# Attention projections: three 256-column products turned into one of 512 and one of 256, with the halves added on VectorE

## What was changed

The high and low parts of `h` now lie side by side in one tile, so that for queries and keys one product takes the high weights against 512 moving columns (high and low `h`), and a second of 256 columns adds low weights by high `h`. For values the weights' two parts are the 512 moving columns. High by high and the cross term end in two halves of a bank, and a slice now takes two banks (4 and 5, or 6 and 7) where it took one. ScalarE copies the first half as before, and VectorE then adds the second half to `qkv` (with the queries' factor). Since the low parts of `h` now share units 4 and 5 with the high ones, the third raw slice buffer moves to where `h` was, and its first load waits for the end of layer 0's experts. The modulation sums from 16 on move to bank 2 or 3, where the transposed probabilities go, and are taken after those have been read.

```diff
-        hTlo = in_weights("h_transposed_low", 4, [P, KD, T], F32R)
-        hThi = nc.alloc_sbuf_tensor_at("h_transposed_high", [P, KD, T], F32R, offset=at_hT)
+        hparts = in_weights("h_transposed_parts", 4, [P, 2, KD, T], F32R)
+        hThi, hTlo = hparts[:, 0], hparts[:, 1]
+        raw_extra = nc.alloc_sbuf_tensor_at("slice_raw", [P, KD, BCOL], F32, offset=at_hT)
...
-            return 3 if n == ADA_SLICES - 1 else 5 if n >= 16 else (6, 7, 4, 5)[n - 12] if n >= 12 else 6 + n % 2
+            return 3 if n >= 17 else 2 if n == 16 else (6, 7, 4, 5)[n - 12] if n >= 12 else 6 + n % 2
...
-        RAW_UNITS = (9, 10, 5, 8)
+        RAW_UNITS = (9, 10, None, 8)
...
+        def proj_banks(n):
+
+            return slice(4 + 2 * (n % 2), 6 + 2 * (n % 2))
...
-            return (17 + h // 2 if h < 10 else 22) if h % 2 and 3 <= h <= 9 or h == 10 else None
+            return 17 + h // 2 if h % 2 == 0 and 2 <= h <= 10 else ADA_SLICES - 1 if h == HEADS - 2 else None
...
-            sp.wait_ge(ada_mm, 9)
+            sp.wait_ge(y_ready, 4 * TT)
+            sp.wait_ge(y_read, 2 * TT + 1)
             load_slice(2)
-            sp.wait_ge(y_ready, 4 * TT)
             sp.dma_start(distT[:, :, :], a["dist"].rearrange("p (t n) -> p t n", t=TT)).then_inc(dist_in, 16)
...
-                nc.scalar.activation(qkv[:, hb % 2, j // 3, j % 3], PS[:, 6 + n % 2, :], ACT.Copy,
-                                     scale=HD ** -0.5 if j % 3 == 0 else 1.0).then_inc(proj_copied, 1)
+                nc.scalar.activation(qkv[:, hb % 2, j // 3, j % 3].rearrange("p (c t) -> p c t", c=2), PS[:, proj_banks(n), 0:T], ACT.Copy,
+                                     scale=HD ** -0.5 if is_query(n) else 1.0).then_inc(proj_high, 1)
...
-            for n in range(1, 12):
-                slice_low(n)
-                if n in (3, 4):
-                    gemv(16, n - 3)
-                if n == 7:
+            def projected(n):
+
+                hb, j = n // 9, n % 9
+                dve.wait_ge(proj_high, n + 1)
+                at = qkv[:, hb % 2, j // 3, j % 3].rearrange("p (c t) -> p c t", c=2)
+                V.scalar_tensor_tensor(at, PS[:, proj_banks(n), T:2 * T], HD ** -0.5 if is_query(n) else 1.0, at,
+                                       ALU.mult, ALU.add).then_inc(proj_copied, 1)
+
+            slice_low(1)
+            slice_low(2)
+            for n in range(9):
+                projected(n)
+                if n in (1, 2):
+                    gemv(16, n - 1)
+                if n == 5:
                     ada_final(16)
-                if n in (7, 8):
-                    gemv(17, n - 7)
+                if n in (5, 6):
+                    gemv(17, n - 5)
+                slice_low(n + 3)
             ada_final(17)
...
                 early = h < HEADS - 1 and not scores_late(h)
+                for n in before:
+                    projected(n)
                 if early:
                     head_scores(h + 1)
-                if (n := sum_of_head(h)) is not None:
-                    ada_final(n)
                 dve.wait_ge(t_mm, h + 1)
                 copy(pT[:, 1], PS[:, 3, :]).then_inc(pT_dve, 1)
...
-                if h == HEADS - 2:
-                    ada_final(ADA_SLICES - 1)
+                for n in after:
+                    projected(n)
+                if (n := sum_of_head(h)) is not None:
+                    ada_final(n)
                 dve.wait_ge(o_mm, h + 1)
...
-                        def parts(ph, pw):
-                            h, cols = (hThi, hTlo)[ph], slice(c * P, (c + 1) * P)
-                            return (w[:, pw, k, cols], h[:, k, :]) if j % 3 < 2 else (h[:, k, cols], w[:, pw, k, :])
-                        last = three(PS[:, 6 + n % 2, c * T:(c + 1) * T], parts, k == 0, k == KD - 1)
+                        cols = slice(c * P, (c + 1) * P)
+                        both = PS[:, proj_banks(n).start + c, :]
+                        if j % 3 < 2:
+                            mm(both, w[:, 0, k, cols], hparts[:, :, k, :], start=k == 0, stop=False)
+                            last = mm(both[:, 0:T], w[:, 1, k, cols], hThi[:, k, :], start=False, stop=k == KD - 1)
+                        else:
+                            mm(both, hThi[:, k, cols], w[:, :, k, :], start=k == 0, stop=False)
+                            last = mm(both[:, 0:T], hTlo[:, k, cols], w[:, 0, k, :], start=False, stop=k == KD - 1)
                 last.then_inc(proj_mm, 1)
...
-                n = sum_of_head(h)
-                if n is not None:
-                    ada_sum(n)
                 if h < HEADS - 1 and not scores_late(h):
                     scores(h + 1)
+                if h == 0:
+                    pe.wait_ge(sum_read, 18)
                 if h:
                     pe.wait_ge(pT_act, h)
                     pe.wait_ge(pT_dve, h)
                     pe.wait_ge(o_ready, h)
-                if h == HEADS - 1:
-                    pe.wait_ge(sum_read, ADA_SLICES)
+                    if sum_of_head(h - 1) is not None:
+                        pe.wait_ge(sum_read, sum_of_head(h - 1) + 1)
...
                 pe.wait_ge(pT_act, h + 1)
                 pe.wait_ge(pT_dve, h + 1)
-                if h == HEADS - 2:
-                    ada_sum(ADA_SLICES - 1)
+                if sum_of_head(h) is not None:
+                    ada_sum(sum_of_head(h))
```

More of the change, by code:

```diff
@@ L298, in build, with is_query @@
         RAW = 4
-        RAW_UNITS = (9, 10, 5, 8)
+        RAW_UNITS = (9, 10, None, 8)
         SLICES = 9 * BATCHES + 4
         def slice_w(n):
+            if RAW_UNITS[n % RAW] is None:
+                return raw_extra[:, :, :]
             return units(RAW_UNITS[n % RAW], 1).rearrange("p (k n) -> p k n", k=KD)
+        def proj_banks(n):
+            return slice(4 + 2 * (n % 2), 6 + 2 * (n % 2))
+        def is_query(n):
+            return n < 9 * BATCHES and n % 9 % 3 == 0
         x_in, cols_in, const_in = sem("x_in"), sem("cols_in"), sem("const_in")
@@ L333, in build @@
         dist_in = sem("dist_in")
-        proj_mm, proj_copied = sem("proj_mm"), sem("proj_copied")
+        proj_mm, proj_high, proj_copied = sem("proj_mm"), sem("proj_high"), sem("proj_copied")
         s_mm, s_biased, max_ready, p_exp, t_mm = sem("s_mm"), sem("s_biased"), sem("max_ready"), sem("p_exp"), sem("p_T_mm")
@@ L568, in load_slice @@
                     src = a["attn_w_out"][n - 9 * BATCHES]
-                sp.dma_start(units(RAW_UNITS[n % RAW], 1), src).then_inc(raw_in[n % RAW], 16)
+                sp.dma_start(slice_w(n), src.rearrange("p (k n) -> p k n", k=KD)).then_inc(raw_in[n % RAW], 16)
             GEMV_LOADS = (9, 13, 19, 24, 28, 33, 39)
@@ L1684, in _ @@
                     if c == 0:
-                        pe.wait_ge(sum_read, ADA_SLICES - 1)
                         pe.wait_ge(proj_copied, 9 * BATCHES)
```

## The program it belongs to

```python
cs = jax.nn.silu(c)
for i in range(DEPTH):                                   # DEPTH = 2
    mod = (cs @ ada_w[i] + ada_b[i])[:, None, :]
    sh1, sc1, g1, sh2, sc2, g2 = jnp.split(mod, 6, axis=-1)
    hm = x * (1.0 + sc1) + sh1
    y = multiscale_pool_mixer(hm, ...) if i % 2 == 0 else dilated_attention_mixer(hm, attn_w_in[j], attn_w_out[j])
    x = layer_norm(ALPHA * x + (1.0 + g1) * y, ln1_g[i], ln1_b[i])
    hf = x * (1.0 + sc2) + sh2
    y = moe_ffn(hf, ...)
    x = layer_norm(ALPHA * x + (1.0 + g2) * y, ln2_g[i], ln2_b[i])

def dilated_attention_mixer(h, w_in, w_out):
    qkv = (h @ w_in).reshape(b, s, 3, 3, 16, 64)         # groups, q/k/v, heads, head size
    ...                                                  # per group: scores, bias by distance, softmax
    return mixed.reshape(b, s, D_MODEL) @ w_out
```

## The kernel as it stood

| what | value |
|---|---|
| time, median of 3 runs | 1489.09 us (1487.87 to 1489.23) |
| time of the profiled execution | 1488.59 us |
| its span in the profile | 1486.4 us |
| busy: PE | 1425.0 us (96%) |
| busy: PEld (weight loads, beside PE) | 809.1 us (54%) |
| busy: DVE (VectorE) | 577.5 us (39%) |
| busy: ACT (ScalarE) | 407.9 us (27%) |
| DMA | 351 GB/s on average |

### Profiler output for the unedited kernel

One profiled execution on the slowest core, in us unless ns is written; L12 is line 12 of the kernel. 1 busy time (PEld: TensorE's weight loads), 2 busy tenths in 40 slices (PEclk: granted clock), 3 DMA queues, 4 the chain that ended last, 5 costly groups with the idle time before them and its releaser, 6 DMA issues.

```text
span 1486.4 us, 19346 instructions
## 1 busy us (share of the span) xinstructions
PE 1425.0 (96%) x7546; PEld 809.1 (54%) x7546; DVE 577.5 (39%) x1109; ACT 407.9 (27%) x636; POOL 57.7 (4%) x44
## 2 busy tenths in 40 slices
PE   6999999999999999989999999699999999999994
PEld 3544444444444444479999998454444444444442
DVE  0575122222222222377767668642222222222225
ACT  1223121212121212254555445421111111212122
POOL 0001300000000000030000000002000000000001
PEclk9999999999999999989999999899999999999997
DMA  9995899999999999968356451659999999999990
GB/s 391 423 427 216 328 413 426 426 427 424 429 424 428 424 428 425 425 263 340 118 195 251 183 203 45 255 213 416 426 427 425 428 425 427 425 427 426 425 397 28
DMA packets 50511, 522.16 MB, mean 351 GB/s; under 512 B 5632, under 2 KB 5888, under 8 KB 8224
## 3 DMA queue, kind: packets, MB, share of 16 engines
q1 hardware_dynamic: 48512, 514.61, 83.3%
q0 software_dynamic: 1952, 6.88, 1.3%
HBM read 520.42 MB, written 1.05 MB: 351 GB/s over the span
## 4 chain that ended last, share of the span: by engine, by line
PE 89%; DVE 4%; DMA 4%; ACT 2%; issue 1%; SPq 0%; DVEq 0%; ACTq 0%
PE psum L1538 30%; PE psum L1563 15%; PE psum L1490 9%; PE psum L1499 9%; PE psum L1589 5%; PE psum L1590 5%; PE psum L1591 5%; DMA weights<-in_ada_w 3%; PE psum L1430 2%; PE psum L1358 2%; DMA weights<-in_sh_w_down 1%; PE psum L1550 1%; PE psum L1696 1%; PE psum L1455 1%; PE psum L1679 1%; PE psum L1403 1%
## 5 line engine op out<-in xcount | busy, mean ns | idle before, releaser
L1538 PE MATMUL psum<-weights,slots_of_tokens 128*64 128x512 f32 x2048 | 450.4, 592 | 0.0
L1538 PEld LDWEIGHTS psum<-weights,slots_of_tokens 128*64 128x64 f32 x2048 | 146.9, 137 | 292.7 <-issue 292.7
L1563 PE MATMUL psum<-weights,hidden_T 128*64 128x512 f32 x1024 | 233.8, 598 | 0.0
L1192 DVE SCALAR_TENSOR_TENSOR slot_rows<-psum,slot_weight,slot_rows 128x512 fp32r<-128x512 f32 x128 | 96.1, 751 | 193.9 <-ACT slot_rows L829 193.9
L1178 DVE TENSOR_TENSOR hidden<-gate,psum 128x256 f32<-128x256 f32 x64 | 27.0, 421 | 368.3 <-ACT gate L821 368.3
L1490 PE MATMUL psum<-slot_matrix,h_parts 128*128 128x512 f32 x576 | 157.3, 399 | 0.0
L1499 PE MATMUL psum<-slot_rows,slots_T 128*128 128x512 f32 x528 | 139.3, 406 | 3.7 <-DVE slot_rows L1192 3.7
L1563 PEld LDWEIGHTS psum<-weights,hidden_T 128*64 128x64 f32 x1024 | 67.8, 136 | 132.8 <-issue 132.8
L821 ACT ACTIVATE gate<-psum 128x256 f32<-128x256 f32 x64 | 24.6, 384 | 404.6 <-PE psum L1538 404.6
L1499 PEld LDWEIGHTS psum<-slot_rows,slots_T 128*128 128x128 f32 x528 | 94.0, 188 | 74.6 <-issue 57.3
L829 ACT ACTIVATE slot_rows<-psum,slot_weight 128x512 fp32r<-128x512 f32 x128 | 88.0, 687 | 136.3 <-PE psum L1563 136.3
(11 more groups left out here) (187 smaller groups left out, 1421.2 us busy)
## 6 DMA issues: line engine op xcount, KB each, us to landing
weights<-in_exp_w_gu SPq DMA_DIRECT2D x128, 2048.0 KB, 14.4
weights<-in_exp_w_down SPq DMA_DIRECT2D x128, 1024.0 KB, 13.9
weights<-in_attn_w_in SPq DMA_DIRECT2D x36, 1024.0 KB, 5.4
weights<-in_ada_w SPq DMA_DIRECT2D x12, 2048.0 KB, 19.5
slots_of_tokens<-in_ada_w SPq DMA_DIRECT2D x11, 2048.0 KB, 8.6
weights<-in_pool_w_in SPq DMA_DIRECT2D x2, 2048.0 KB, 25.9
weights<-in_pool_w_out SPq DMA_DIRECT2D x2, 2048.0 KB, 23.3
weights<-in_sh_w_gu SPq DMA_DIRECT2D x2, 2048.0 KB, 10.4
```

The source lines that it names most:

```text
L1192: V.scalar_tensor_tensor(yw[:, 1, c], PS[:, BD + half, :], wslot[:, 0:1], yw[:, 0, c].bitcast(F32), ALU.mult, ALU.subtract).then_inc(lo.yl, 1)
L1538: last = mm(PS[j * SLOTS:(j + 1) * SLOTS, BGU, :], XgT[ob][:, k, s0:s0 + SLOTS], gu_w(ws + j)[:, k, :], start=k == 0, stop=k == KD - 1, ti ...
L1563: last = mm(PS[j * SLOTS:(j + 1) * SLOTS, BD + half, :], HT[:, k, j * SLOTS:(j + 1) * SLOTS], dn_w(ws + j)[:, k, half * HALF:(half + 1) * ...
```

## A guess before measuring

TensorE was taken to bound the projections. From 1489.1 us, 7.5 us of product stream came off and 1.5 us for late heads came back, giving about 1483 us (predicted 1483.0, range 1479.5 to 1487.0).

## Timing with the edit

New time over old: 0.9982, so close to no change.

The changed kernel takes 1486.55 us (median of 20 runs, 1483.91 to 1489.66) against 1489.28 us of the kernel before (median of 20 runs, 1487.84 to 1491.05). The ratio is 0.9982, with a 95% interval of 0.9976 to 0.9989: 2.7 us faster (1.6 to 3.6).

The account below looks back on a forecast made before the run.

Parts of the forecast that it names:

- The bottleneck: Projections, 760 to 800 us: TensorE busy all 40.00 us, so a shorter product stream shortens the end.
- The stream's saving: TensorE's projection products: 576 triples become pairs, each saving about 13 ns, 7.5 us in all.
- the price of the pair: One k of a projection: 0.23 + 0.12 = 0.35 us for two products, against 0.36 us for three.
- The price of the additions: VectorE's 36 additions from PSUM, about 0.69 us each, mostly absorbed by slack; 1 to 2 us lost on the path.
- late low parts and late biases inside the heads: Attention heads: slice_low (2.28 us) or the scores' bias comes late in some, costing 1 to 2 us.
- The layout: Later load of slice 2 and sums in bank 3: their waits should be over, so no cost.
- The strongest rival: Twelve heads with projections: additions before scores make VectorE pacemaker, about 1 us each, 1493.6 us; slower had chance 0.10.

Follow-up runs that it names:

- the grouped order: Against the changed kernel: per column block eight wide products, then eight narrow ones, and here also VectorE's 36 additions left out; 1481.97 us, ratio 0.9948 to before.

## Afterwards

### Why the prediction was wrong

The main cause of the small gain of 2.7 us, where about 6 were forecast: the shorter stream of products saved about 5 us instead of 7.5, and VectorE's additions gave 2 to 3 us of it back as waits of TensorE. With the additions left out (and with them one term of the result) the same kernel gained 6.0 us (ratio 0.9960), and in the trace the stretch from the first projection product to the first output product then fell from 254.02 and 253.27 us (two executions of the changed kernel) to 251.10 us; before the change it was 256.19 us.

- **The bottleneck was named rightly.** The prediction said that TensorE limits the projections and that its stream sets the end. It still does: 39.61 of 40 us busy between 760 and 800 us, VectorE 33.08.
- **The stream's saving was mis-sized: 7.5 us forecast, 4.7 and 5.3 us in two executions (without the first slice, which runs partly at the low clock; 7.3 us of the forecast belong to the other 35).** The step that failed is the price of the pair, put together from products of 512 columns among themselves (about 0.227 us) and of 256 among themselves (0.120 us). Alternating, a pair took 0.346 us in some slices, as forecast, and 0.354 us in the rest, about half the saving against 0.360 before. Between two executions of the changed kernel 7 of the 35 slices changed their pace; while slices followed each other without a break, the pace never changed. Making the 512 columns of queries and keys one contiguous piece did not end it; issuing eight wide products and then eight narrow ones made all unbroken blocks read equal, at 0.349 us a pair, and the 35 slices 5.7 us shorter than before. With three products put back and no additions, the kernel took 1487.64 us, so the pairs were worth 4.0 us by the timed ratios and 4.6 us by the traces. What sets the pace at the start of a stream stays open.
- **The price of the additions was mis-sized: 1.5 us forecast, 2.2 to 2.9 us by the traces, 3.3 and 4.5 us by the timed ratios of two pairs of kernels with and without them** (each ratio is uncertain by 1 to 2 us). Each addition cost the 0.69 us that was forecast. The place was wrong: the prediction looked for late low parts and late biases inside the heads, and none of those held TensorE up there. TensorE waited instead where the addition lengthens a hand-over that had no slack: the first scores of each batch need the last slice of its queries, keys and values, and waited 2.0 us in all, four times (0.5 us of it only replaced a wait for the first softmax); and ahead of the heads slice 4 waited 1.15 us longer than before in one execution and 1.47 us in the other for a bank whose addition stood in VectorE's queue behind modulation sums. A part of that delay is no addition's: with the additions left out slice 4 was still 0.25 us late (0.11 us in the grouped order), for its low part behind the same sums.
- **Some of those sums are slow, with and without the change.** The prediction drew on VectorE's busy time in a window where GpSimd was idle. Between 664 and 670 us, while GpSimd multiplied and added, two steps of the sums took 2.77 and 2.78 us instead of 0.75; each began while a GpSimd instruction ran and ended 0.54 to 0.55 us after it. The kernel before has the same two slow steps, but no bank was waiting behind them. The Trainium skill (SBUF — State Buffer, section "SBUF: two separate sides") describes a port pair that VectorE, when it has two SBUF inputs, and GpSimd work that reads SBUF lock against each other for whole instructions; the trace agrees in so far as these steps have two SBUF inputs and, of 56 between 600 and 1000 us, only these two, beside GpSimd's elementwise work, took more than 0.76 us.
- **The layout was forecast to cost nothing, and that held**: with three products and no additions the kernel took 1487.64 us, 1.9 us less than before (0.6 to 3.3), of which the trace shows 0.5 us in the stretch; where the rest comes from was not settled.
- **The strongest rival, VectorE as pacemaker with 1 us lost in each of twelve heads, did not come.** VectorE keeps 7 us of idle time in the 40 us window from 760 to 800 us, and TensorE waited for additions at four scores and one slice only, 3.0 us in all.
- **The clock in the tail was not forecast, and it is as large as the gain.** From the first to the last output product the kernel before took 42.80 us at a mean granted clock of 0.96. In five of the six traces with 512 columns in the projections, both of the changed kernel among them, it was 45.12 to 45.18 us at 0.89; in the sixth 40.87 us at 1.00; with three products of 256 and no additions 43.34 us at 0.92. So in the traces of the changed kernel the tail took back 2.3 us, about what the stretch had gained, and the timed 2.7 us contain a share of it that is not known. The timed runs do not settle whether the change makes the low clock likelier: over whole executions the granted clock was 0.9828 on average in 20 runs of the changed kernel and 0.9835 in 36 of the kernel before, each with a scatter of 0.002. Among the runs at 0.984 and more the two medians lie 3.8 us apart (1484.8 and 1488.7), among the rest 2.2 us.

### What to carry to other kernels

Price a product in the order in which it will run: the pace of wide products among themselves and of narrow ones among themselves did not add up when they alternated. When work moves to an idle engine, its busy share tells little; look for the hand-overs that had just enough cover, here a copy hidden behind 1.0 us of products, and ask what one more step in that chain does. In an engine's queue, the last step that frees a buffer should not stand behind work that nobody awaits; another order was not tried here. And where the clock of a later stage differs from execution to execution, compare the changed stage by itself, and several traces of each kernel.

### What the runs showed of the hardware that was not expected

- An alternating stream of 512- and 256-column products runs at one of two steady paces, 0.346 or 0.354 us a pair, at a granted clock of 1.00, and keeps it as long as nothing comes between (40 of 40 unbroken seams of slices, against 42 of 96 broken ones); a uniform stream of 256-column products held 0.120 us in all 35 slices of both traces that had one.
- VectorE's step `sums + weights x condition` on 512 columns: 0.75 us alone, 2.8 us beside GpSimd's elementwise work on 1024 columns.
